# Filler products taken out of a one-core transformer layer: in the routing, and between the first two transposing steps

**Trace summary.** The page is one execution under the profiler, slowest core; times in us unless marked ns, Lnnn a source line. Parts: engine busy times, 40 slices in busy tenths (PEclk is TensorE's granted clock), DMA queues, the critical chain, the costliest instruction groups (busy, mean ns, idle before and its releaser), DMA issues.

```text
span 1356.9 us, 16705 instructions
## 1 busy us (share of the span) xinstructions
PE 1308.2 (96%) x6861; PEld 688.2 (51%) x6861; DVE 414.7 (31%) x768; ACT 351.6 (26%) x554; POOL 28.8 (2%) x69
## 2 busy tenths in 40 slices
PE   9999999999999999999999999999999999999996
PEld 8799899998886333333333333333333332333332
DVE  5754666656443121111211121111211111211112
ACT  3574675844443111111111121111111111111101
POOL 1000000000200000000000000000000000000000
PEclk9999999999999999999999999999999999999998
DMA  8434344455659999999999999999999999999994
GB/s 289 174 138 152 117 168 175 165 186 186 214 215 412 384 428 427 426 429 427 430 426 430 427 430 427 428 429 427 428 428 430 427 429 427 430 427 429 428 426 200
DMA packets 63581, 470.92 MB, mean 347 GB/s; under 512 B 6677, under 2 KB 6894, under 8 KB 38702
## 3 DMA queue, kind: packets, MB, share of 16 engines
q1 hardware_dynamic: 62012, 469.54, 83.9%
q0 software_dynamic: 320, 0.66, 0.2%
q10 hardware_dynamic: 1202, 0.08, 0.1%
HBM read 469.21 MB, written 1.05 MB: 347 GB/s over the span
## 4 chain that ended last, share of the span: by engine, by line
PE 69%; DMA 26%; ACT 2%; DVE 2%; issue 1%; SPq 0%; POOL 0%; ACTq 0%; DVEq 0%; POOLq 0%
DMA ring<-in_w_gu 26%; PE bank L1332 21%; PE bank L1649 19%; PE bank L1695 12%; PE bank L1581 3%; PE bank L1598 2%; PE bank L1496 2%; PE bank L1590 1%; PE bank L1685 1%; PE bank L1349 1%; PE bank L1390 1%; PE bank L1642 1%; PE bank L1286 1%; PE bank L1676 1%; PE bank L1515 1%
## 5 line engine op out<-in xcount | busy, mean ns | idle before, releaser
L1649 PE MATMUL bank<-ring,mat 128*64 128x512 f32 x2048 | 459.7, 597 | 23.1 <-DMA ring<-in_w_gu 22.9
L1649 PEld LDWEIGHTS bank<-ring,mat 128*64 128x64 f32 x2048 | 138.9, 137 | 323.4 <-issue 267.9
L1695 PE MATMUL bank<-ring,work_t 128*64 128x512 f32 x1024 | 229.5, 601 | 0.7 <-ACT work_t L821 0.7
L1332 PE MATMUL bank<-hi,halves 128*128 128x256 f32 x1216 | 223.2, 284 | 1.7 <-DVE lo L910 1.7
L815 ACT ACTIVATE work<-work 128x512 f32<-128x512 f32 x32 | 20.1, 629 | 715.0 <-DVE work L1213 715.0
L1332 PEld LDWEIGHTS bank<-hi,halves 128*128 128x128 f32 x1216 | 191.0, 192 | 2.5 <-DVE lo L910 2.3
L1332 PE MATMUL bank<-lo,halves 128*128 128x256 f32 x608 | 171.9, 283 | 0.0
L1213 DVE TENSOR_SCALAR work<-bank 128x512 f32<-128x512 f32 x32 | 22.1, 692 | 455.4 <-PE bank L1649 455.4
L1695 PEld LDWEIGHTS bank<-ring,work_t 128*64 128x64 f32 x1024 | 72.2, 138 | 134.8 <-issue 131.4
L886 DVE TENSOR_TENSOR halves<-raw,halves 128x2048 fp32r<-128x2048 f32 x54 | 121.8, 2289 | 55.2 <-ACT halves L615 55.2
L1332 PEld LDWEIGHTS bank<-lo,halves 128*128 128x128 f32 x608 | 116.6, 192 | 0.1
(11 more groups left out here) (262 smaller groups left out, 895.7 us busy)
## 6 DMA issues: line engine op xcount, KB each, us to landing
ring<-in_w_gu SPq DMA_DIRECT2D x127, 2048.0 KB, 39.3
ring<-in_w_dn SPq DMA_DIRECT2D x63, 2048.0 KB, 39.4
raw<-in_w_in SPq DMA_DIRECT2D x15, 2048.0 KB, 7.8
raw<-in_wkv_x SPq DMA_DIRECT2D x4, 2048.0 KB, 8.6
raw<-in_w_branch_m SPq DMA_DIRECT2D x2, 2048.0 KB, 8.0
raw<-in_w_branch_d SPq DMA_DIRECT2D x2, 2048.0 KB, 7.9
raw<-in_w_out SPq DMA_DIRECT2D x2, 2048.0 KB, 8.8
raw<-in_wq_x SPq DMA_DIRECT2D x2, 2048.0 KB, 8.7
```

The lines of the kernel that those rows point to most:

```text
L1332: last = pe.matmul(out, still(a, kk), moving(b, kk), start=kk + a + b == 0, stop=kk == KC - 1 and a == 1)
L1649: last = pe.matmul(dst[half * CAP:(half + 1) * CAP, :], xg[:, 2 * j + k, :], ring[:, slots[j], c:c + HALF], start=False, stop=j + k == 4, ...
L1695: last = pe.matmul(dst[half * CAP:(half + 1) * CAP, 0:cols.stop - cols.start], work_t[:, c * P + h * CAP:c * P + (h + 1) * CAP], ring[:, s ...
```

**Starting point.**

| | us |
|---|---|
| three runs | 1356.59, 1356.84, 1358.13 (median 1356.84) |
| the profiled execution: its time, its span | 1358.65, 1356.9 |
| TensorE's mean granted clock, of full speed | 0.994 |
| first six fillers (12 records), on the chain of waits | 1.19 to 6.67 |
| second six fillers (12 records), on the chain of waits | 6.87 to 9.69 |
| first products of a projection (line 1349, 64 records) | from 11.69, 14.05 long |
| busy time of the fillers' third call (10 records) | 429.10 to 431.50 |
| gather for expert 0 (line 1581), its transposes (1590), its bias (1642) | 1.94, 0.74 and 0.71 long, the first from 434.10 |
| first products on the ring (line 1649) | from 438.99 |
| granted clock near the end | 1.00 to 1334.5, 0.50 from 1335 to 1341.5, 1.00 again from 1342 |

**Computes.**

```python
def reference(x, mem, ...):
    x = x + hybrid_mixer(rmsnorm(x, norm_mix[l]), w_in[l], ...)
    x = x + cross_attention(rmsnorm(x, norm_xattn[l]), rmsnorm(mem, norm_mem[l]), ...)
    x = x + moe(rmsnorm(x, norm_ffn[l]), w_router[l], b_router[l], w_gu[l], b_gu[l], w_dn[l], b_dn[l])
    return rmsnorm(x, norm_final)

def moe(h, w_r, b_r, w_gu, b_gu, w_dn, b_dn):
    logits = (t @ w_r + b_r).astype(jnp.float32)
    top_v, top_i = lax.top_k(logits, TOP_K)
    top_w = jax.nn.softmax(top_v, axis=-1)
    combine = jnp.sum(jax.nn.one_hot(top_i, N_EXPERTS) * top_w[..., None], axis=1)
    def expert(acc, p):
        gu = t @ wgu + bgu
        ...
        return acc + c[:, None] * y, None
```

**Modification.** The second and the third call of `keep_warm` are removed. The first one, with six products, stays, as does everything else. No result depends on the fillers.

```diff
             pe.wait_ge(consts_done, 2)
             pe.wait_ge(gain_in, 16)
             pe.transpose(A[3][:, 0:KC], vec_rows[0:KC, :], ident[0:KC, 0:KC]).then_inc(vec_ready, 1)
-            keep_warm(6)
...
                 elif step == "route":
-                    keep_warm(5)
                     pe.wait_ge(mask_ready, 1)
```

**Forecast.** The prediction took TensorE to set the pace at the head and saturated loads to do so after the routing. Its terms summed as 1356.8 - 1.3 (head) + 3.8 (routing clock) = 1359.3 us, range 1355.2 to 1363.0.

**After the run.** Run time stayed within half a per cent, up by 0.23%.

The changed kernel is slower: 1361.77 us median of 17 runs (1358.73 to 1363.90), against 1358.58 us for the kernel before in 17 runs beside it (1356.41 to 1361.04). The ratio is 1.0023, with a 95% interval of 1.0015 to 1.0030, which is 2 to 4 us. The forecast was 1359.3 us from a base of 1356.8, or 0.18% more. The time measured is 2.5 us above the forecast, and 1.7 us of that lie in the base, as its three runs lay in the faster part of what more runs then showed.

What follows compares the result with a forecast made beforehand.

Steps and rivals of the forecast that it cites:

- the loss reaches the end: From the routing on: ring full, loads then saturated, so each microsecond by which expert 0 starts later ends up in the time.
- The routing's term: Routing: gather, transposes, bias and part of the first ring products take up to twice their time, 3 to 5 us, taken as 3.8.
- the fall of the clock behind the fillers' gap: Routing: TensorE idle about 2.7 us, then granted clock 0.50 as in the last expert; likelier than not.
- The term at the head: Head: without the second fillers the second tile's transposes start earlier and the first projection about 1.3 us sooner, carried through.
- TensorE is busy almost without a break: From the head until the routing: the ground for carrying the 1.3 us saving through.
- the sum: Whole kernel: 1356.8 - 1.3 + 3.8 = 1359.3 us, 0.18% more; chance of slower by over 0.2% 0.48.

**Why the prediction came out right in its direction, and where its terms were off.**

**The main cause is TensorE's clock in the routing.** With the five filler products of the routing taken out and nothing else changed, the kernel took 1360.62 us against 1358.67, a ratio of 1.0020 (1.0010 to 1.0030); with only the second fillers at the head taken out it took 1357.84 us, a ratio of 1.0002 (0.9988 to 1.0016). The whole change came to 1.0023 (1.0015 to 1.0030) in 17 runs. (The ratios are not the quotients of the medians, which are 1.0014 and 0.9994.) Without the routing's fillers TensorE idles 2.76 us while VectorE picks the experts. In all three traces of kernels without them the granted clock dropped from 1.00 (2.4 GHz) to 0.50 (1.2 GHz) at the start of this stretch, 0.1 to 1.1 us behind the last logits product, and the gather of the first expert's tokens, 1.94 us at full clock, took 2.84, 2.82 and 3.29 us. In all three with fillers it stayed at 1.00. The mean granted clock of all runs agrees: 0.9939 over 35 runs of the kernel before and 0.9937 with only the head's fillers out, but 0.9914 with only the routing's fillers out and 0.9905 and 0.9898 in the two sets of runs of the whole change. In two of the three traces the idle time had hardly begun when the clock fell, so the 3.73 us of small logits products ahead of it may have their part in the fall; what is shown is that it came without the fillers and not with them.

**That the loss reaches the end was right.** The forecast held that the ring of ten slots is full at the routing, so that loading waits for the first expert's products and then runs saturated to the end. The longest wait of the loads there was 18.8 us before and 20.1 after, and 22.1 us in the run with only the routing's fillers out. From then on the distance is kept: in the traces of before and after the first ring product is 4.34 us later after the change, and the last expert's down products are 4.2 us later. With ten fillers instead of five in the routing, which delays the gather by 1.16 us at full clock, the last expert's ring products came 1.11 us later after the first logits product.

**The routing's term was too large.** The forecast gave the fall of the clock behind the fillers' gap as likelier than not, and it came; but it came at the start of the gap and not behind it. The forecast of its cost was 3.8 us, on the ground that gather, transposes, bias and a part of the ring products would all run at half clock. The trace of the change shows 1.21 us up to the first ring product: the low clock began right behind the logits and spent more than a third of its length (to 435.16 of about 432.6 to 439.4 us) while TensorE had nothing to do, so that it was over before the transposes. A second trace of the same kernel shows 1.2 us as well. In the trace with only the routing's fillers out the clock fell twice, and the second spell slowed the ring products. Carried on to the last expert, ahead of its own half-clock spell, the three traces have lost 1.26, 1.59 and 2.99 us since the first logits product. So the term is 1.3 to 3.0 us by trace, and about 2 us by the medians; the forecast lies above all three.

**The term at the head was too large as well, the other way.** The forecast took 1.3 us off and carried them through to the routing. In the profiled run the clock fell to 0.50 at 9.3 us, behind the now broken-up transposes, until 12.7; the first projection started 0.44 us earlier and took 14.64 us instead of 14.05, and by 28.6 us nothing was left. With only the head's fillers out the clock held and TensorE came 0.9 us earlier to the gates, but then waited 0.5 us for VectorE to split the next weights; about 0.5 us of the saving was there at the logits, against the trace with only the routing's fillers out. In the second trace of the whole change the first projection did start 1.26 us earlier, as forecast, but it then waited 0.3 us for a load and 0.3 us for VectorE. What failed there is carrying the saving through. The forecast had read that TensorE is busy almost without a break and had not asked who comes next in line when it gets faster. So that the sum, 2.5 us, came near the measured 2 to 4 us is in part luck: two errors lean against each other.

**What the sum did not have at all is chance.** The profiled difference of the whole change is 3.1 us, and read by itself it looks like 3.1 us lost between 28 and 425 us, where not a line was changed. Two more spells of half clock stood there, near 81 and 166 us, and each cost 1.5 to 1.6 us: TensorE came 1.54 us late behind the first and 3.11 us late behind the second. The one near 81 needs no cause in the change: near 80 us each of the other four traces has one, also that with ten fillers in the routing and none taken out, and near 54 us there is one in the traces of before and after and in none of these four. The idle time at the one near 166 us, 1.66 us of waiting for ScalarE's `work_t`, is in the trace of before too, and there the clock held. The Trainium skill (TensorE: Matmul & The Clock Gate, section "What's actually happening") says that what decides over the clock is not reset when a kernel starts and that the number of slow products differs from run to run for the same kernel. The page speaks of a kernel's start; the traces show the like in its middle: the same instructions met the low clock in two traces of six near 54 us and in five of six near 80. It fits that 17 runs of the changed kernel spread over 5.2 us (1358.73 at a mean clock of 0.993, 1363.90 at 0.988). Whether the change makes the spell near 164 to 166 us likelier is open: it stood in both traces of the whole change and in none of the other four, and the mean granted clock of the whole change (0.9905 and 0.9898) is a little below that with only the routing's fillers out (0.9914), but these are too few to show it.

**What stays open.** How often the second spell in the routing comes, and so how the 2 us of the medians split into runs with 1.3 and runs with 3.0, would take many more traces. With ten fillers, the routing came 1.2 us later at full clock, and the time moved by 0.04% (0.06% less to 0.14% more): that a delay in the routing costs its own length at the end is borne out within the trace (1.11 us at the last expert, and a loads' wait of 20.0 us for 18.8), while that time is too uncertain to show it. Nor is it shown what brings the clock down behind the logits, the idle time or the small products ahead of it.

**What to carry to other kernels.**

Work that nobody reads can be worth its place where an engine idles for 2 to 3 us just ahead of products that set when a saturated stream of loads begins again; look at the granted clock over the products behind the gap, not at the gap. Before a saving at TensorE is carried through, ask which engine has the next block ready and when: of 1.3 us forecast about 0.5 arrived. And where the clock's spells fall by chance, one trace against one trace can place a loss where nothing was changed, so compare several traces, and stage by stage.

**What the runs showed of the hardware.**

The clock fell at places where TensorE idled for less than 3 us, and at most of them not in every trace. With the routing's fillers out, where 2.76 us of idle time follow 3.73 us of logits products of 32 columns, it fell in three traces of three, 0.2, 1.1 and 0.1 us behind the last logits product. At a wait of 1.66 us it fell in two traces of six, at 166.3 us as the wait ended and at 163.9 us within it. At the head it fell in one of the three traces without the second fillers, where TensorE had paused for 1.28 and 0.32 us around eight short transposes; with pauses of 1.19 and 0.37 us, and of 0.75 and 0.36 us, it held. It fell at 440.4 us in the run with only the routing's fillers out, where pauses of 0.70 and 0.87 us separate small products; the same pauses stand in the other five traces, where it held. The Trainium skill (TensorE: Matmul & The Clock Gate, section "HAM oscillation — how this bites in real kernels") describes a loop in which waiting for data lets the clock fall, so that the next batch of products starts slowly. The traces agree in what follows, as the gather behind the wait took 2.84 to 3.29 us for 1.94; here the wait is for VectorE and not for a transfer, and the clock fell near its start.
